# Woven gate and output products shared out by VectorE's scan columns, in a streaming encoder layer

## The chip, the cores and the metric

The kernel runs on one core of a Trainium2 chip. The metric is the device time of one execution in microseconds. Before the change the median of three runs is 1422.21 us (1421.07 to 1425.15).

## What is computed

One layer of a hybrid encoder, for a prompt of 2048 frames and a sample of 32 frames, model width 1024. Each frame is normalised and projected to eight parts; a stick-breaking attention over 8 heads of width 64 and a sliding-window attention give two halves of 512; each half is multiplied by the SiLU of its gate, and the whole goes through an output projection and is added to the input. All in float32. The parts that matter here, from the reference:

```python
z = rms_norm(x, norm_g) @ w_in            # split into sb_q, sb_k, sb_v, sb_gate, win_q, win_k, win_v, win_gate

def stick_breaking(q, k, v, q_pos, k_pos):
    z = jnp.einsum('bqhd,bkhd->bhqk', q, k).astype(jnp.float32) * (HEAD_DIM ** -0.5)
    mask = k_pos[None, :] < q_pos[:, None]
    log_keep = jnp.where(mask, jax.nn.log_sigmoid(-z), 0.0)
    after = lax.cumsum(log_keep, axis=3, reverse=True) - log_keep
    w = jnp.where(mask, jnp.exp(jax.nn.log_sigmoid(z) + after), 0.0)
    return jnp.einsum('bhqk,bkhd->bqhd', w.astype(v.dtype), v)

mixed = jnp.concatenate([sb_o.reshape(B, T, SB_WIDTH) * jax.nn.silu(sb_gate),
                         win_o.reshape(B, T, WIN_WIDTH) * jax.nn.silu(win_gate)], axis=-1)
return x + mixed @ w_out
```

The weights of the stick-breaking attention are sigmoid(z) times the product of sigmoid(-z) over all later allowed keys. That product is a running product, for which VectorE's scan is used.

## The kernel before

A front stage (up to some 640 us) does the norms, the projections but for most of the gates, and the window attention. Then comes the stage that matters here, `stick_breaking_stage`. It runs through slots c from -24 to 355, and every engine has its own loop over the slots, with semaphores between them.

The attention has 320 slots, 0 to 319, four to a unit. A unit is a query block q of 512 frames (four of them), a head h and a key block; head h of block q has q+1 units, first the diagonal one. A slot is 128 queries (or, in the second half of the work, 128 keys) of a unit. In a diagonal unit slot j scores only 128*(j+1) keys; in all others 512. So a head has 4 slots in block 0, 8 in block 1, 12 in block 2 and 16 in block 3, and the blocks begin at slots 0, 32, 96 and 192.

In slot c each engine does its part of different steps of the pipeline:

- TensorE, in this order: four transposes of the weights of slot c (`turn`, L2209, tile c_turn; fewer in a diagonal unit); the scores of slot c+8 (`front`, L2197 and L2198, and L2200 for the mask; tile c_score, two banks); the woven products of the slot; and the mixing product of slot c-3 with the values (`mix`, L2222 and L2223, tile c_o).
- ScalarE: the high part of the turned weights (`back_hi`, L2054), two sigmoids of the scores of slot c+8 (`sigmoids`, L2043 keep and L2046 take), then what the woven pieces want (L2071, L2080), weight splits (L1434), and the high part of the gated mix (L2091).
- VectorE: the scan of slot c+7 (`scan`, L2126), the low part of the turned weights (`back_lo`, L2134), then the low part of the gated mix (L2160), the SiLU product (L2145) or the residual (L2153).
- GpSimd: the weights of slot c+5 (`weigh`, L2016), the gating of the mixed rows (L2023), the low parts of the woven weights (L1440).

The scores of a slot wait until the scan of two slots before has been done, since there are two banks. The mixing products of all slots of a head accumulate in one bank, c_o, which is the only one. After a head's last one, in the fourth slot of the next head, `finish` empties it: ScalarE copies its upper half (L2059), ahead of its other work of that slot, and VectorE adds the lower half (L2139), behind its scan and ahead of `back_lo`. The first mixing product of the next head (L2222), which stands at the end of TensorE's work of the same slot, waits for that addition.

The woven products are the rest of the gate projection (GATE pieces) and the output projection (OUT pieces), with transposes of the output to rows (ROWS pieces, L2257). A GATE or OUT piece has 8 atoms, each a set of three products (L2242, L2243, L2244; high by high, high by low, low by high) with 512 columns, or 272 in the pieces of frames 0 to 543; a ROWS piece is one atom of four transposes. A piece belongs to a phase. Phase 0 fills slots -24 to 1, phase 1 slots 2 to 91, phase 2 slots 92 to 191, phase 3 slots 192 to 317, and the last one slots 328 to 349 (`FILL_SPAN`). `flow_pieces` (L1349 and after) gives each atom a slot: the atoms of a phase, each at its cost (0.00135 us a column, 0.44 for rows), are laid evenly over its slots. A weight chunk is used by one or two pieces; the slots of its splits on ScalarE and GpSimd (`HI_SLOTS`, `LO_SLOTS`) and the loads of the raw weights follow from the slot in which the chunk two before begins. What follows a piece (sigmoid, SiLU, store, copy, residual) is done in the slot in which the piece ends or one or two after it.

Of the kernel before, what the change touches and what calls it, by code (L numbers as in the profile page):

```python
# [18 lines left out]
P = 128  # L19
# [6 lines left out]
SB = 512  # L26
NSB = T // SB
QB = SB // P
# [1276 lines left out]
SB_SLOTS = PHASE_START[NSB]  # L1305
# [21 lines left out]
UNITS = []  # L1327
# [21 lines left out]
def flow_pieces():  # L1349

    pieces, chunk = [], 0
    halves = lambda b: [(0, 272), (272, 272)] if b == 0 else [(0, SB)]

    def add(kind, phase, b, m, first=0, cols=0):
        pieces.append(Piece(len(pieces), kind, phase, b, m, first, cols, chunk))

    for phase in range(PHASES):  # L1360
        if phase < NSB:
            for m in range(DT):
                for first, cols in halves(phase):
                    add(GATE, phase, phase, m, first, cols)
                chunk += 1
        if phase:
            for m in range(DT):
                for first, cols in halves(phase - 1):
                    add(OUT, phase, phase - 1, m, first, cols)
                    if m and first == 0:  # L1370
                        add(ROWS, phase, phase - 1, m - 1)
                chunk += 1
            add(ROWS, phase, phase - 1, DT - 1)
            if phase == 1:
                for half in range(2):
                    add(SROWS, phase, phase - 1, half)
    for p in pieces[:EARLY]:
        p.slots = [SLOT_0] * p.atoms
    last = [p for p in pieces if p.phase == NSB and p.kind == OUT][:2]
    for p, slot in zip(last, LAST_OUTS):  # L1380
        p.slots = [slot] * (DT - 1) + [LAST_ATOMS]
    for phase, (lo, hi) in FILL_SPAN.items():
        mine = [p for p in pieces[EARLY:] if p.phase == phase and p not in last]
        total, done = sum(p.cost * p.atoms for p in mine), 0.0
        for p in mine:
            for _ in range(p.atoms):
                p.slots.append(lo + int(done * (hi - lo) / total))
                done += p.cost
    return pieces


class FlowWeights:
# [4 lines left out]
    def __init__(self, nc, s, ctx):  # L1397
        sem = lambda name: ctx.enter_context(nc.semaphore(f"f_{name}"))
        self.w_raw, self.w_hi, self.w_lo = [s.weights.raw], list(s.weights.hi), list(s.weights.lo)
        self.w_in = [sem(f"w_in{n}") for n in range(2)]  # L1400
        self.w_hi_ready, self.w_lo_ready, self.flow_ready = sem("w_hi_ready"), sem("w_lo_ready"), sem("flow_ready")
        self.pieces = flow_pieces()
        chunks = {}
        for p in self.pieces:
            if p.kind in (GATE, OUT):
                chunks.setdefault(p.chunk, p)
        self.chunks = [chunks[j] for j in range(len(chunks))]
# [961 lines left out]
```

## Time and profile before

| what | us |
|---|---|
| median of three runs | 1422.21 |
| profiled execution | 1422.19 |
| its span in the trace | 1420.4 |
| TensorE busy | 1358.3 (96%) |
| VectorE busy | 1032.8 (73%) |
| ScalarE busy | 896.0 (63%) |
| GpSimd busy | 596.4 (42%) |
| mean granted clock of TensorE | 0.996 of 2.4 GHz |

The engines are named PE (TensorE matmul), PEld (TensorE weight load), DVE (VectorE), ACT (ScalarE), POOL (GpSimd) and SP (the queue that issues DMAs). Products on TensorE are pipelined: each is shown with a length of some 0.4 us, but the next one starts 0.23 us after it. So a stretch of time in which TensorE does nothing is best read from start to start. In time, slot 0 begins at about 662 us, block 1 at 735, slot 92 at 872, block 3 at 1099, and the last transposes of slot 319 are at 1362.

### The profile page before, as it was taken

What the parts mean: (1) busy time and instruction counts of PE and PEld (TensorE: products, weight loads), DVE (VectorE), ACT (ScalarE), POOL (GpSimd) and SP (SyncE); (2) the same over time, 40 slices, a digit from 0 to 9 for tenths busy, and PEclk for the clock granted to TensorE, in tenths of its full rate; (3) what the DMA queues carried; (4) which work ended last, traced back from release to release, by engine and by line L of the source; (5) the groups of instructions that cost most, each with busy time, mean ns of one, the idle gap of its engine ahead of it and who ended that gap; (6) DMA issues with size and microseconds to landing.
All of it is one profiled execution on the core that took longest, in us unless ns stands there. A gap on an engine that the chain in (4) does not pass through costs nothing.

```text
span 1420.4 us, 23663 instructions
## 1 busy us (share of the span) xinstructions
PE 1358.3 (96%) x7794; PEld 1155.6 (81%) x7794; DVE 1032.8 (73%) x1468; ACT 896.0 (63%) x1975; POOL 596.4 (42%) x540
## 2 busy tenths in 40 slices
PE   6999999999999999998999999999999999999988
PEld 5788877888888888888878998777888887788767
DVE  4667776676786676454787778888878998888941
ACT  6643444555555455335777777777777888788831
POOL 4120011101102003234577565776565786665842
PEclk9999999999999999999999999999999999999999
DMA  8126765646555555587789866655765655445644
GB/s 285 40 98 230 276 219 170 175 131 164 160 161 153 149 153 157 164 266 215 218 255 256 243 163 183 205 175 172 221 178 160 200 167 154 139 124 153 190 122 119
DMA packets 267536, 254.39 MB, mean 179 GB/s; under 512 B 22448, under 2 KB 198184, under 8 KB 266648
## 3 DMA queue, kind: packets, MB, share of 16 engines
q1 hardware_dynamic: 267416, 252.88, 60.0%
q8 instruction: 64, 1.05, 0.3%
q14 instruction: 56, 0.46, 0.1%
HBM read 165.84 MB, written 87.16 MB: 178 GB/s over the span
## 4 chain that ended last, share of the span: by engine, by line
PE 47%; issue 2%; DMA 2%; POOL 2%; DVE 2%; SPq 2%; ACT 1%; POOLq 0%; DVEq 0%; ACTq 0%
PE c_turn L2209 8%; PE bank L2242 7%; PE bank L2243 7%; PE bank L2244 7%; PE c_o L2222 4%; PE c_score L2197 4%; PE c_score L2198 4%; PE c_o L2223 4%; PE bank L2257 1%; DMA gateT<-c_part 1%; POOL c_weight L2016 1%; PE c_score L2200 1%; DVE f_kept L2126 1%; DMA c_o_in<-oT 1%; SPq L1473 0%
## 5 line engine op out<-in xcount | busy, mean ns | idle before, releaser
L2016 POOL TENSOR_TENSOR c_weight<-cache_k_rows,f_kept 128x512 f32<-128x512 f32 (+2 forms) x320 | 307.2, 978 | 143.3 <-PE c_turn L2209 121.7
L104 PE MATMUL bank<-XH,w_w_hi 128*128 128x512 f32 (+1 forms) x736 | 277.0, 376 | 2.1 <-POOL w_w_lo L76 1.5
L2126 DVE TENSOR_TENSOR_SCAN f_kept<-f_keep,f_kept,c_score 128x513 f32<-128x513 f32 x192 | 245.4, 1278 | 26.8 <-ACT cache_k_rows L2046 15.1
L106 PE MATMUL bank<-XH,w_w_lo 128*128 128x512 f32 (+1 forms) x736 | 258.6, 351 | 0.0
L105 PE MATMUL bank<-XL,w_w_hi 128*128 128x512 f32 (+1 forms) x736 | 257.9, 350 | 0.0
L2054 ACT ACTIVATE c_w_hi<-c_turn 128x512 fp32r<-128x512 f32 (+1 forms) x320 | 171.7, 537 | 123.8 <-PE c_turn L2209 121.5
L2134 DVE TENSOR_TENSOR c_w_lo<-c_turn,c_w_hi 128x512 fp32r<-128x512 f32 (+1 forms) x320 | 191.6, 599 | 60.9 <-ACT c_w_hi L2054 58.5
L2043 ACT ACTIVATE f_keep<-c_score 128x512 f32<-128x512 f32 (+2 forms) x320 | 170.6, 533 | 13.0 <-PE c_score L2200 6.8
L2046 ACT ACTIVATE cache_k_rows<-c_score 128x512 f32<-128x512 f32 (+2 forms) x320 | 173.0, 541 | 0.2 <-POOL c_weight L2016 0.2
L2209 PE MATMUL c_turn<-ident,c_weight 128*128 128x128 f32 x1088 | 171.6, 273 | 0.1
L2209 PEld LDWEIGHTS c_turn<-ident,c_weight 128*128 128x128 f32 x1088 | 134.2, 140 | 29.8 <-DVE c_w_lo L2134 1.3
L104 PEld LDWEIGHTS bank<-XH,w_w_hi 128*128 128x128 f32 x736 | 139.7, 190 | 20.8 <-issue 3.4
L106 PEld LDWEIGHTS bank<-XH,w_w_lo 128*128 128x128 f32 x736 | 139.4, 189 | 18.4
L105 PEld LDWEIGHTS bank<-XL,w_w_hi 128*128 128x128 f32 x736 | 140.0, 190 | 16.7 <-issue 3.4
L2197 PE MATMUL c_score<-f_k,f_q 128*128 128x512 f32 (+2 forms) x320 | 142.1, 444 | 8.6 <-DVE f_kept L2126 8.5
L76 POOL TENSOR_TENSOR w_w_lo<-w_w_raw,w_w_hi 128x1024 fp32r<-128x1024 f32 x17 | 41.9, 2462 | 247.8 <-ACT w_w_hi L71 247.5
L2222 PE MATMUL c_o<-c_w_hi,f_v 128*128 128x512 f32 (+1 forms) x320 | 118.7, 371 | 11.9 <-issue 11.3
L2126 DVE TENSOR_TENSOR_SCAN f_kept<-f_keep,c_score 128x128 f32<-128x128 f32 (+3 forms) x128 | 104.5, 816 | 24.7 <-ACT cache_k_rows L2046 17.6
L2198 PE MATMUL c_score<-f_k,f_q 128*128 128x512 f32 (+2 forms) x320 | 117.5, 367 | 0.0
L2223 PE MATMUL c_o<-c_w_lo,f_v 128*128 128x512 f32 (+1 forms) x320 | 117.2, 366 | 0.0
L514 DVE RECIPROCAL a_root<-a_root 128x512 f32<-128x512 f32 (+1 forms) x25 | 68.7, 2748 | 37.0 <-ACT a_root L367 37.0
L1138 DVE TENSOR_TENSOR b_pt_lo<-b_pt,b_pt_hi 128x512 fp32r<-128x512 f32 x64 | 44.0, 688 | 64.4 <-ACT b_pt_hi L1029 64.3
(263 smaller groups left out, 2966.2 us busy)
## 6 DMA issues: line engine op xcount, KB each, us to landing
f_k<-k_parts SPq DMA_DIRECT2D x80, 256.0 KB, 3.9
f_v<-v_parts SPq DMA_DIRECT2D x80, 256.0 KB, 2.7
w_w_raw<-in_w_in SPq DMA_DIRECT2D x34, 512.0 KB, 4.5
f_q<-q_parts SPq DMA_DIRECT2D x64, 256.0 KB, 4.9
v_parts<-b_vpart SPq DMA_DIRECT2D x16, 512.0 KB, 3.5
c_gate_in<-gateT SPq DMA_DIRECT2D x32, 256.0 KB, 3.5
c_o_in<-oT SPq DMA_DIRECT2D x32, 256.0 KB, 4.1
f_w_raw<-in_w_out SPq DMA_DIRECT2D x16, 512.0 KB, 4.6
```

Source lines behind the costliest of these rows:

```text
L104: pe.matmul(out, w.hi[n][:, dt, :], xh, start=(dt == 0), stop=False)
L105: pe.matmul(out, w.hi[n][:, dt, :], xl, start=False, stop=False)
L106: last = pe.matmul(out, w.lo[n][:, dt, :], xh, start=False, stop=(dt == DT - 1))
L2016: pool.tensor_tensor(weight[:, u.number % 2, j, 0:n], take[:, j, 0:n], kept[:, j, 1:n + 1], ALU.mult).then_inc(weighted, 1)
L2046: act.activation(take[:, j, 0:n], score[c % 2][:, 0:n], ACT.Sigmoid, scale=SCALE)\
L2126: dve.tensor_tensor_scan(kept[:, j, down], keep[:, c % 2, down], score[c % 2][:, 0:1].to_broadcast([P, n]), above, ALU.mult, ALU.bypass).t ...
L2134: dve.tensor_tensor(w_lo[n][:, cols], turn_ps[c % 2][:, cols], f32(w_hi[n][:, cols]), ALU.subtract).then_inc(lo_ready, 1)
L2197: pe.matmul(out, flow.q[u.e][:, 0, P * j:P * j + P], keys, start=True, stop=False)
L2198: last = pe.matmul(out, flow.q[u.e][:, 1, P * j:P * j + P], keys, start=False, stop=not u.diagonal)
L2209: last = pe.transpose(turn_ps[c % 2][:, j * P:(j + 1) * P], weight[:, u.number % 2, j, n * P:(n + 1) * P], s.ident[:])
L2222: pe.matmul(o_ps[:, cols], v, w_hi[n][:, cols], start=(u.diagonal and n == 0), stop=False)
L2223: pe.matmul(o_ps[:, cols], v, w_lo[n][:, cols], start=False, stop=(u.last and n == QB - 1)).then_inc(mixed, 1)
```

## The change

The atoms of phases 1, 2 and 3 are no longer laid evenly over the slots of their phase. A new function `slot_rooms` gives each slot a room. For slot c it takes the columns that VectorE scans there (those of slot c+7) and the columns of its subtraction (those of slot c), at 0.0025 and 0.00135 us a column, as the need; and what TensorE has of its own in the slot (scores of slot c+8, mixing product of slot c-3, transposes of slot c, 0.09 us besides). All needs are scaled by one pace so that the phase's total fits, a slot's own work is taken off, and what is left, at least zero, is its room. The atoms then fill the rooms in their old order. In the other phases the rooms are all equal, as before. Nothing else is edited; no atom is added, left out or done in another order.

```diff
     for phase, (lo, hi) in FILL_SPAN.items():
         mine = [p for p in pieces[EARLY:] if p.phase == phase and p not in last]
         total, done = sum(p.cost * p.atoms for p in mine), 0.0
+        rooms = slot_rooms(lo, hi, total) if 1 <= phase < NSB else [total / (hi - lo)] * (hi - lo)
+        slot, filled = lo, rooms[0]
         for p in mine:
             for _ in range(p.atoms):
-                p.slots.append(lo + int(done * (hi - lo) / total))
+                while done >= filled and slot < hi - 1:
+                    slot += 1
+                    filled += rooms[slot - lo]
+                p.slots.append(slot)
                 done += p.cost
     return pieces
+
+
+def slot_rooms(lo, hi, total):
+    def cols(c):
+        if not 0 <= c < SB_SLOTS:
+            return 0, 0, 0
+        u, j = UNITS[c // QB], c % QB
+        return u.width(j), SB - P * j if u.diagonal else SB, (QB - j if u.diagonal else QB)
+
+    need, own = [], []
+    for c in range(lo, hi):
+        scan, low = cols(c + 7)[0], cols(c)[1]
+        need.append(0.0025 * scan + 0.00135 * low)
+        own.append(0.00045 * 2 * (cols(c + 8)[0] + cols(c - 3)[1]) + 0.108 * cols(c)[2] + 0.09)
+    pace = (total + sum(own)) / sum(need)
+    rooms = [max(0.0, pace * a - b) for a, b in zip(need, own)]
+    scale = total / sum(rooms)
+    return [scale * r for r in rooms]
```

Worked out, the atoms of some slots before and after (a head of each block; h marks atoms of 272 columns, r a piece of transposes):

| slots | before | after |
|---|---|---|
| 2, 3 (block 0) | 2, 2 | 2, 0 |
| 4 to 7 (block 0) | 1, 2, 1, 2 | 3, 1, 1, 0 |
| 16 to 19 (block 0) | 2, 1, 2, 1 | 3, 1, 1, 0 |
| 56 to 63 (block 1) | 3h, 2h+r, 3h, 2h, 3h, 3h, 3h, 2h+r | 5h, 1h, 0, 2h, 3h+r, 4h, 5h, 4h |
| 108 to 119 (block 2) | 1, 1, 2, 1, 1, 2, 1, 1, 2, 1, 1, 2 | 2, 1, 1, 1, 3, 0, 1, 1, 2, 1, 2, 1 |
| 240 to 255 (block 3) | 1, 1, 1, 1, 1, 2, then ten times 1 | 1, 1, 1, 1, 1, 1, 2, 1, 2, 0, 0, 1, 1, 1, 2, 1 |
| 312 to 317 (block 3) | 1, 2, 1, 1, r, r | 2r, 0, 0, 0, 0, 0 |

## Rows read from the trace of the kernel before

**Rows 1.** The page, busy time, share of the span and instructions of each engine.
```profile
PE 1358.3 (96%) x7794; PEld 1155.6 (81%) x7794; DVE 1032.8 (73%) x1468; ACT 896.0 (63%) x1975; POOL 596.4 (42%) x540
```
**Rows 2.** Busy times by stretch, blocks 0 and 3: length, engines, clock, DMA share, GB/s.
```profile
662.00:735.00 73.00, 70.22 (x406) 59.60 (x405) 56.06 (x83) 53.93 (x128) 47.13 (x49) 1.00 0.78 228
...
1099.00:1352.00 253.00, 245.43 (x1338) 202.93 (x1336) 228.64 (x278) 210.89 (x430) 177.57 (x165) 1.00 0.56 162
```
**Rows 3.** TensorE's waits, 640 to 1360 us: us in total, times, longest.
```profile
PE c_o L2222 <- issue: 11.3, 18, 1.3
PE c_score L2197 <- DVE f_kept L2126: 8.5, 9, 2.7
```
**Rows 4.** Timeline, end of a head in block 0, slots 14 and 15.
```profile
692.05 0.42 PE L2197 MATMUL c_score<-f_k,f_q 128*128 128x384 f32 x1
...
693.70 0.95 DVE L2126 TENSOR_TENSOR_SCAN f_kept<-f_keep,c_score 128x384 f32<-128x384 f32 x1 [0.53 <-ACT cache_k_rows L2046]
...
694.13 0.45 PE L2242 MATMUL bank<-f_hi,w_w_hi 128*128 128x512 f32 x1
694.16 0.60 ACT L2059 ACTIVATE c_o_sum<-c_o 64x512 f32<-64x512 f32 x1
...
694.79 0.68 DVE L2139 TENSOR_TENSOR c_o_sum<-c_o,c_o_sum 64x512 f32<-64x512 f32 x1
...
695.34 0.40 PE L2244 MATMUL bank<-f_hi,w_w_lo 128*128 128x512 f32 x1
...
695.57 0.47 PE L2222 MATMUL c_o<-c_w_hi,f_v 128*128 128x512 f32 x1
```
**Rows 5.** Timeline, end of a head before block 3, slots 194 and 195.
```profile
1103.18 0.48 PE L2197 MATMUL c_score<-f_k,f_q 128*128 128x512 f32 x1
...
1105.11 1.28 DVE L2126 TENSOR_TENSOR_SCAN f_kept<-f_keep,f_kept,c_score 128x513 f32<-128x513 f32 x1 [0.25 <-issue]
...
1105.94 0.39 PE L2244 MATMUL bank<-f_hi,w_w_lo 128*128 128x512 f32 x1
...
1107.20 0.47 PE L2222 MATMUL c_o<-c_w_hi,f_v 128*128 128x512 f32 x1 [0.87 <-issue]
```
**Rows 6.** Timeline, end of a head in block 1, slots 58 and 59.
```profile
793.26 0.42 PE L2197 MATMUL c_score<-f_k,f_q 128*128 128x384 f32 x1
...
796.45 0.29 PE L2242 MATMUL bank<-XH,w_w_hi 128*128 128x272 f32 x1
...
796.70 0.29 PE L2244 MATMUL bank<-XH,w_w_lo 128*128 128x272 f32 x1
...
797.00 0.47 PE L2222 MATMUL c_o<-c_w_hi,f_v 128*128 128x512 f32 x1
```
**Rows 7.** Timeline, the two longest waits for a scan after slot 0.
```profile
729.27 0.48 PE L2197 MATMUL c_score<-f_k,f_q 128*128 128x512 f32 x1 [1.56 <-DVE f_kept L2126]
...
932.54 0.47 PE L2197 MATMUL c_score<-f_k,f_q 128*128 128x512 f32 x1 [1.41 <-DVE f_kept L2126]
```
**Rows 8.** Timeline, ScalarE: half a weight split, a copy, a short sigmoid.
```profile
1183.05 0.67 ACT L1434 ACTIVATE f_w_hi<-w_w_raw 128x512 fp32r<-128x512 f32 x1
1183.66 0.60 ACT L2054 ACTIVATE c_w_hi<-c_turn 128x512 fp32r<-128x512 f32 x1
...
1186.19 0.38 ACT L2043 ACTIVATE f_keep<-c_score 128x256 f32<-128x256 f32 x1
```
**Rows 9.** Timeline, transposes of slots 313 and 319.
```profile
1352.08 0.66 PE L2209 MATMUL c_turn<-ident,c_weight 128*128 128x128 f32 x4
...
1362.37 0.65 PE L2209 MATMUL c_turn<-ident,c_weight 128*128 128x128 f32 x4
```
**Rows 10.** Waits before slot 0 in the timeline, and busy times after the second.
```profile
645.19 0.41 PE L2197 MATMUL c_score<-f_k,f_q 128*128 128x384 f32 x1 [0.68 <-DVE f_kept L2126]
...
650.07 0.77 PE L2197 MATMUL c_score<-f_k,f_q 128*128 128x512 f32 x1 [2.67 <-DVE f_kept L2126]
...
649.91:653.32 3.41, 3.25 (x13) 3.09 (x14) 2.03 (x4) 2.20 (x4) 0.00 (x0) 0.51 0.37 100
```

## The prediction

> **What bounds the kernel now.** I read the totals first, then the stretches of the attention stage, then the waits of TensorE, and last the timeline around each wait. The totals give TensorE 96% busy and VectorE 73% [rows 1]. By stretch, the first and the last of the four query blocks keep TensorE 96 and 97% busy, VectorE 77 and 90% [rows 2]; the two between them lie between, but for TensorE's 99% in block 1. So although VectorE is the second engine, it isn't the bound: the products of a slot follow one another every 0.23 to 0.24 us (six start from 694.13 to 695.34 in [rows 4]), and the sum of all of them is fixed by the reference. Moving products from one slot to another changes nothing of that sum. What can change is only the time in which TensorE stands still, and the waits name two kinds of it [rows 3]. One is the first mixing product of a head (c_o, L2222, "issue"), 11.3 us in 18 waits. The other is a score product (L2197) that waits for a scan of VectorE, 8.5 us in 9 waits, of which 3.3 us (0.68 and 2.67, [rows 10]) lie before slot 0, where the change does nothing. The change is aimed at the second kind, of which 5.1 us are left to gain; the first kind is the one to watch.
>
> The first kind has a clear chain. There is one accumulator bank, c_o. The mixing product of the next head may only start when ScalarE has copied the upper half out (L2059) and VectorE has added it to the lower half (L2139). On VectorE that addition is queued behind the scan of the same slot, which waits for ScalarE's sigmoids (L2046) of the scores of the slot before. I measure from the start of that score product to the start of the mixing product. For query block 0: scores 692.05, scan 693.70 to 694.65, addition 694.79 to 695.47, mixing product 695.57 [rows 4]. Without the 0.1 by which ScalarE's copy (694.16 to 694.76) was late there, that is 3.4 us. From block 2 on the scan has 513 columns and the chain is 4.0 us: 1103.18 to 1107.20, with the scan from 1105.11 [rows 5]. What TensorE has to do in that time decides whether it waits: two slots' scores, transposes and mixing products, 1.6 us (1.4 in block 0, whose mixing products are narrower), and the woven products of those two slots, 0.69 us for a set of three with 512 columns (0.23 each) and 0.375 for one with 272 (three by 0.125, 796.45 to 796.70 in [rows 6]).
>
> **The change part by part.** It adds no instruction and takes none away; only the slots of the woven products in phases 1, 2 and 3 move (slots 2 to 317), and with them their copies, multiplications and stores, which follow a piece's end, and the weight splits, which follow a chunk's start. I worked the new slots out from the formula and the list of pieces. In a diagonal unit, where scans are short, slots get few products, and slots of full scans more. Four sums follow.
>
> Block 0 (slots 2 to 31): a head has four slots, which get 3, 1, 1, 0 sets of products where they had 2, 1, 2, 1 or 1, 2, 1, 2. The last of the four is the one in which the chain ends. TensorE is ready for the mixing product 2.06 us after the scores (694.13 less 692.05, one set in the slot before and none in this one) [rows 4], the chain takes 3.4: a wait of 1.35 us for each of the six heads with slots 7 to 27, 8.1 us. Slot 3 has two sets in the slot before, so ScalarE's copy starts later; the path from the last mixing product of the head before (copy 0.60, addition 0.68 [rows 4], and the steps between engines, 1.6 us) sets the end: 0.9 us. Before, this kind cost some 1.8 us in the eight heads (0.3 in slots 19, 23 and 27, 0.9 in slot 31). Together +7.2 us.
>
> Block 1 (slots 32 to 91): eight slots to a head, and in the two that cover the chain now two or three sets of 272 columns each: 793.26 to 797.00 is 3.74 us, of which TensorE works all but 0.17 [rows 6]. After the change these two slots hold 0 and one 512 set (slot 43), one and one small set (51, 75, 83 and one like it with 0 and two, 59), one and two (67), one and one large (35), none and one group of transposes (91). Ready after 1.6 us plus these, against 3.4: waits of 1.1, 1.1 four times, 0.7, 0.65 and 1.4, 8.1 us. Before: 1.3. So +6.8 us.
>
> Block 2: twelve slots to a head. Five heads that had 2+1 sets (or two sets and transposes) in the two slots get 1+1, and one comes out a little better. The wait is 1.03 us with 1+1 (4.02 less 2.99: 1103.18 to 1106.17) [rows 5] and 0.3 to 0.7 with 2+1: +2.0 us. Block 3: six of the eight heads have 1+1 before and after, one gains and one loses, so -0.1. The four give +15.9 us.
>
> What the change may gain: the waits for scans, 5.1 us from slot 0 on [rows 3]. The two longest, 1.56 and 1.41 us [rows 7], end stretches in which ScalarE waited for a product that waited for a DMA, and VectorE had run out of copies to subtract; more room in slots of full scans helps VectorE to catch up, the late DMA stays. Between 0 and 5.1 gained, I take half, -2.6. The end: rows and products of slots 313 to 317 move to 312 and before, so slots 313 to 319 are no longer stretched by them. They take 10.3 us now (1352.08 to 1362.37) with 3.6 us of moved work in them [rows 9]; what remains runs at the pace of transpose, ScalarE copy and VectorE subtraction, two slots in 2.1 us, so about 6 us for six slots: -0.7 us.
>
> Slots without products are new: 24 outside block 0, in which TensorE needs 1.2 to 1.3 us. ScalarE needs 0.60 for its copy and some 0.38 for each of two sigmoids, 1.1 to 1.4 us with their overlap, and 0.67 more where half a weight split falls there [rows 8]; the two buffers of each step leave it a slot of slack. I cost it at nothing, since these slots follow one of 2.5 us in which the engines catch up, but up to 0.6 us in half of them, 7 us, if that cover is gone. Weight splits come at least one slot before their use; only chunk 15 has so little, nothing or 0.5 us.
>
> The sum: 15.9 - 2.6 - 0.7 = +12.6 us on the profiled execution's 1422.19 us (span 1420.4), which is the median of the runs (1422.21) too: 1434.8 us.
>
> A rule bears on this. The Trainium skill (Perfetto Trace Analysis, Optimization Strategy) says that the same gap, repeating on the engine that should be saturated, can mean that there isn't enough SBUF or PSUM for the next tile. The trace agrees: the gap comes once a head, at the one bank c_o. By that rule no sharing out by scans removes it.
>
> **The rivals.** (A) The scan is what holds TensorE more often than the waits say, and a slot with few products lets ScalarE and VectorE run ahead, so that the head's addition comes early. For it: VectorE is 90% busy in block 3 [rows 2]. Against it: the chain starts at TensorE's own score product, so nothing can be earlier than 3.4 us after it. All 5.1 us of scan waits and 0.7 at the end gone, and the chain no longer than its cover: 1416.4 us. This is the one on the other side; it decides if the chain from scores to mixing product is under 2.1 us in block 0. (B) The chain is shorter in emptier slots, so that its waits add 6 us, and all scan waits go: 6 - 5.1 - 0.7, 1422.4, no change. (C) The chain waits as forecast, and ScalarE falls behind in the empty slots: +7, and no scan wait saved, +2.6: 1444.4. (D) The clock. After a standstill of 2.67 us TensorE's granted clock was 0.51, the lower level of 1.2 GHz, for 3.4 us [rows 10], and that costs about 1.7 us. After 1.56 us of standstill [rows 7] it stayed at 2.4 GHz. If the fourteen new waits of 1.1 to 1.4 us each brought one such fall, it would be +24: 1459. The Trainium skill (TensorE: Matmul & The Clock Gate, Part 1) says that activity lifts the throttle and that an array that has stood idle falls back to the half rate; by that rule short waits between busy slots cost no clock, and the trace agrees.
>
> **How the numbers follow.** Forecast, 0.73: 1434.8, in itself 1428 to 1441. A 0.06, B 0.09, C 0.10, D 0.02. The range has to leave out no more than 2 in 10: it takes in the forecast with its tails and half of C, up to 1444, and below it reaches to 1427, where scan waits all go and the chain waits come 3 us short. A measurement can tell about 0.3%, 4.3 us. Slower by more: forecast, C and D less a little, 0.84; within it 0.10; faster 0.06.
>
> **What would show it.** In the profile after: c_o L2222 waits rise from 11 to about 25 us, most of the rise in blocks 0 and 1; each head of block 0 has a mixing product 3.4 us after its scores; L2197's waits for scans fall from 8.5 to about 6; the sum of the start-to-start times of the products is as before; the granted clock stays at 1.00. The prediction is wrong if the c_o waits stay at 11 (then A or B), or if score products or transposes wait in the empty slots for ScalarE (then C).

## The result, and the profile after

| what | before | after |
|---|---|---|
| median of the runs, us | 1422.86 (1421.07 to 1425.15, 4 runs) | 1438.53 (1437.85 to 1438.94, 4 runs) |
| ratio, 95% interval | | 1.0109 (1.0091 to 1.0126) |
| profiled execution, its span | 1422.19, 1420.4 | 1437.85, 1436.1 |

The change makes the kernel 15.7 us slower. The lines below L1393 stand 28 further down now: the turn is L2237, the score product L2225, the scan L2154, the mixing product L2250, its bank's copy L2087 and addition L2167.

The page of the kernel after, busy time, share of the span and instructions of each engine, answers to [rows 1]:

```profile
PE 1360.2 (95%) x7794; PEld 1157.0 (81%) x7794; DVE 1034.5 (72%) x1468; ACT 894.1 (62%) x1975; POOL 594.3 (41%) x540
```

The same instructions with the same work; what grew is the time in which TensorE stands still. Its waits from 640 to 1380 us (total, times, longest) answer to [rows 3]:

```profile
PE c_o L2250 <- issue: 29.7, 30, 2.3
PE c_score L2225 <- DVE f_kept L2154: 5.2, 4, 3.0
PE c_turn L2237 <- DVE c_w_lo L2162: 2.1, 2, 1.9
```

The first mixing product of a head waits 30 times in the attention stage, which has 31 changes of head, and for 29.7 us in total; before it was 18 times and 11.3 us. The scan waits fell as meant: only 1.5 of the 5.2 us lie behind slot 0 (3.7 us are the two before it), where there were 5.1. So the change saves 3.6 us of the waits that it aims at and adds 18.4 us of the other kind. The view counts only the time behind the shown end of the product before; read from start to start each of these waits is some 0.17 us longer, small ones appear that it does not list, and the c_o waits of the 31 changes of head come to 16.7 us before and 34.9 us after, which is +18.2. The turn's wait for 1.9 us is at 1377 us, in the last slots of all.

By block the view splits the c_o waits so (limits where the blocks begin in either trace; the forecast's differences are worked out from start to start, which changes them by 0.2 us at most):

| block | before | after | difference | forecast |
|---|---|---|---|---|
| 0 | 0.7 | 8.5 | +7.8 | +7.2 |
| 1 | 0.2 | 7.2 | +7.0 | +6.8 |
| 2 | 3.4 | 5.5 | +2.1 | +2.0 |
| 3 | 7.1 | 8.6 | +1.5 | -0.1 |

Timeline of the kernel after, the end of a head in block 0, slots 14 and 15; it answers to [rows 4]:

```profile
691.59 0.42 PE L2225 MATMUL c_score<-f_k,f_q 128*128 128x384 f32 x1
...
692.60 0.39 PE L2272 MATMUL bank<-f_hi,w_w_lo 128*128 128x512 f32 x1
...
693.05 0.48 PE L2225 MATMUL c_score<-f_k,f_q 128*128 128x512 f32 x1
693.20 0.59 ACT L2087 ACTIVATE c_o_sum<-c_o 64x512 f32<-64x512 f32 x1
693.26 0.94 DVE L2154 TENSOR_TENSOR_SCAN f_kept<-f_keep,c_score 128x384 f32<-128x384 f32 x1
...
693.60 0.22 PE L2228 MATMUL c_score<-causal_r,ident_r 128*128 128x128 f32 x1
...
694.23 0.68 DVE L2167 TENSOR_TENSOR c_o_sum<-c_o,c_o_sum 64x512 f32<-64x512 f32 x1
695.01 0.47 PE L2250 MATMUL c_o<-c_w_hi,f_v 128*128 128x512 f32 x1 [1.19 <-issue]
```

This is the chain of the forecast: from the scores at 691.59 to the mixing product at 695.01 it is 3.42 us, as before. ScalarE's copy is done at 693.79, early; the addition starts 0.03 us after the scan. TensorE has one woven set in slot 14 and none in slot 15, starts its mask product at 693.60 and then stands still. The next product follows 0.06 us after such a mask product where nothing waits (692.02 and 692.08), so the standstill from start to start is 695.01 - 693.60 - 0.06 = 1.35 us, the forecast's number.

One head of block 0 had more. Timeline, slots 26 and 27:

```profile
718.44 0.42 PE L2225 MATMUL c_score<-f_k,f_q 128*128 128x384 f32 x1
...
719.98 1.34 DVE L2188 TENSOR_TENSOR XL<-c_o_in,XH 128x544 fp32r<-128x544 f32 x1
...
721.24 0.94 DVE L2154 TENSOR_TENSOR_SCAN f_kept<-f_keep,c_score 128x384 f32<-128x384 f32 x1
...
723.00 0.47 PE L2250 MATMUL c_o<-c_w_hi,f_v 128*128 128x512 f32 x1 [2.33 <-issue]
```

Here the subtraction of the gated mix (L2188) of the slot before, which VectorE does ahead of this scan, ran late and for 1.34 us, and the chain was 4.56 us long (718.44 to 723.00). The shortest of this line takes 0.68 us; GpSimd's split of a weight ran beside this one from 719.44 to 720.73, but no run tests whether that made it long. After this wait TensorE's clock fell, and busy time of the stretch (length, PE, PEld, DVE, ACT, POOL, clock, DMA share, GB/s) shows the lower level of 1.2 GHz:

```profile
723.66:727.08 3.42, 3.42 (x12) 2.84 (x11) 3.16 (x5) 2.29 (x4) 1.38 (x3) 0.50 1.07 360
```

That is rival D once, not fourteen times, for about half of 3.42 us.

In block 3 the chain is longer in some heads. Timeline, slots 290 and 291:

```profile
1321.20 0.48 PE L2225 MATMUL c_score<-f_k,f_q 128*128 128x512 f32 x1
...
1323.06 0.68 DVE L2181 TENSOR_TENSOR c_res<-bank,c_res 128x512 f32<-128x512 f32 x1
...
1323.65 1.27 DVE L2154 TENSOR_TENSOR_SCAN f_kept<-f_keep,f_kept,c_score 128x513 f32<-128x513 f32 x1
...
1325.74 0.47 PE L2250 MATMUL c_o<-c_w_hi,f_v 128*128 128x512 f32 x1 [1.37 <-issue]
```

The residual addition of a woven piece (L2181) now falls ahead of the scan in the very slot where the chain ends, and the chain is 4.54 us instead of 4.02 [rows 5]. Three heads (slots 275, 291, 307) are late in this way: they wait 1.37, 1.37 and 1.26 us, where they waited 0.60, 0.87 and 0.87 before. That it is the residual addition is new, but not that a VectorE operation stands ahead of this scan. Timeline of the kernel before, slots 226 and 227:

```profile
1169.56 0.48 PE L2197 MATMUL c_score<-f_k,f_q 128*128 128x512 f32 x1
...
1171.16 1.52 DVE L2160 TENSOR_TENSOR XL<-c_o_in,XH 128x512 fp32r<-128x512 f32 x1
...
1172.60 1.27 DVE L2126 TENSOR_TENSOR_SCAN f_kept<-f_keep,f_kept,c_score 128x513 f32<-128x513 f32 x1
...
1174.68 0.47 PE L2222 MATMUL c_o<-c_w_hi,f_v 128*128 128x512 f32 x1 [1.27 <-issue]
```

The chain was 5.12 us there, with three sets in the two slots. After the change the same head has 4.29 us.

The slots without products show a small price too. Timeline of the kernel after, the start of slot 251, behind slots 249 and 250, which have no woven product:

```profile
1237.14 0.60 PE L2237 MATMUL c_turn<-ident,c_weight 128*128 128x128 f32 x4
1237.27 0.50 ACT L2074 ACTIVATE cache_k_rows<-c_score 128x384 f32<-128x384 f32 x1
...
1237.82 0.47 PE L2225 MATMUL c_score<-f_k,f_q 128*128 128x512 f32 x1
```

The score product starts 0.68 us after the transposes, where 0.36 us is usual (1235.77 and 1236.13), and just behind ScalarE's second sigmoid (1237.77). The same 0.33 us stands in slots 251, 267, 283 and 299, 1.3 us in all; the waits view lists none of it.

### The profile page after: what moved, and what is told of

Its sections match the earlier page's. It is cut to its first block, busy times and chain, and to the rows that moved or that the text cites. A ratio compares the mean times of both kernels' runs of the same rounds, so it can differ in the third digit from the quotient of the medians.

```text
span 1436.1 us, 23663 instructions
## 1 busy us (share of the span) xinstructions
PE 1360.2 (95%) x7794; PEld 1157.0 (81%) x7794; DVE 1034.5 (72%) x1468; ACT 894.1 (62%) x1975; POOL 594.3 (41%) x540
## 4 chain that ended last, share of the span: by engine, by line
PE 50%; issue 3%; SPq 1%; DMA 1%; ACT 1%; DVE 1%; POOL 1%; ACTq 0%; POOLq 0%; DVEq 0%
PE c_turn L2237 8%; PE bank L2270 8%; PE bank L2271 8%; PE bank L2272 8%; PE c_o L2250 5%; PE c_score L2225 5%; PE c_score L2226 4%; PE c_o L2251 4%; PE bank L2285 1%; DMA gateT<-c_part 1%; PE c_score L2228 1%; SPq L1501 0%; DMA w_w_raw<-in_w_in 0%; POOL c_weight L2044 0%; DVE s_kept L1675 0%
## 5 line engine op out<-in xcount | busy, mean ns | idle before, releaser
L2154 DVE TENSOR_TENSOR_SCAN f_kept<-f_keep,f_kept,c_score 128x513 f32<-128x513 f32 x192 | 245.5, 1279 | 34.3 <-ACT cache_k_rows L2074 20.4
L2237 PE MATMUL c_turn<-ident,c_weight 128*128 128x128 f32 x1088 | 172.0, 273 | 2.2 <-DVE c_w_lo L2162 2.1
L2237 PEld LDWEIGHTS c_turn<-ident,c_weight 128*128 128x128 f32 x1088 | 134.2, 140 | 32.3 <-POOL c_weight L2044 2.4
L2250 PE MATMUL c_o<-c_w_hi,f_v 128*128 128x512 f32 (+1 forms) x320 | 120.1, 375 | 29.7 <-issue 29.7
L2225 PE MATMUL c_score<-f_k,f_q 128*128 128x512 f32 (+2 forms) x320 | 142.1, 444 | 5.6 <-DVE f_kept L2154 5.2
L2154 DVE TENSOR_TENSOR_SCAN f_kept<-f_keep,c_score 128x128 f32<-128x128 f32 (+3 forms) x128 | 104.3, 814 | 16.4 <-ACT cache_k_rows L2074 9.7
L2250 PEld LDWEIGHTS c_o<-c_w_hi,f_v 128*128 128x128 f32 x320 | 60.1, 188 | 49.8 <-issue 39.8
```

The source lines that it names most:

```text
L2154: dve.tensor_tensor_scan(kept[:, j, down], keep[:, c % 2, down], score[c % 2][:, 0:1].to_broadcast([P, n]), above, ALU.mult, ALU.bypass).t ...
L2225: pe.matmul(out, flow.q[u.e][:, 0, P * j:P * j + P], keys, start=True, stop=False)
L2237: last = pe.transpose(turn_ps[c % 2][:, j * P:(j + 1) * P], weight[:, u.number % 2, j, n * P:(n + 1) * P], s.ident[:])
L2250: pe.matmul(o_ps[:, cols], v, w_hi[n][:, cols], start=(u.diagonal and n == 0), stop=False)
```

## The experiments

Each kernel was compared with the kernel before on the same chip, and differences are taken from that kernel's median there; the medians of before were 1421.72 us (19 runs) beside the first four kernels (the two halves, the swap in the changed kernel, all covers filled), 1422.49 (31 runs) beside the next four (covers kept, the floor, the swap in the kernel before, covers filled in blocks 2 and 3) and 1423.05 (11 runs) beside the last two. For each I give the c_o and scan waits of TensorE from 640 to 1380 us, and where needed the length of a block from the first score product made in its first slot to that of the next block's (slots 0, 32, 92, 192; the last one ends with the last score product of all, in slot 311). For the kernel before these lengths are 72.1, 137.5, 226.6 and 250.0 us, for the kernel after 74.7, 150.1, 225.0 and 257.4, of which 3.5 in the last are the five sets of slots 312 to 315 that moved ahead of its end. The new sharing also moves 4.2 us of woven products from block 0 to block 1 (counted from the slots of the atoms), so those two are best taken together: 209.6 us before, 224.8 after.

**One half of the change at a time: phase 1 only (blocks 0 and 1).**

```diff
-        rooms = slot_rooms(lo, hi, total) if 1 <= phase < NSB else [total / (hi - lo)] * (hi - lo)
+        rooms = slot_rooms(lo, hi, total) if phase == 1 else [total / (hi - lo)] * (hi - lo)
```

> The new sharing in phase 1 alone (slots 2 to 91), phases 2 and 3 even as before. Cover theory (what counts is how many woven products stand in the two slots that end with the first mixing product of a head): nearly all of the change's loss lies here, since the waits of c_o rise by about 15 us in blocks 0 and 1 and by 2 in blocks 2 and 3: 1437 us (1435 to 1439), 1.010 of before. Scan theory (VectorE's columns are the bound, and the sharing helps where VectorE is 84 to 90% busy, in blocks 2 and 3): this kernel is slower than the changed one, 1441 or more.

Measured: 1437.48 us (1437.04 to 1439.19, 4 runs), ratio 1.0109 (1.0088 to 1.0130). c_o waits 26.5 us, scan waits 6.2. Phase 1 alone costs 15.8 us.

**Phases 2 and 3 only (blocks 2 and 3).**

```diff
-        rooms = slot_rooms(lo, hi, total) if 1 <= phase < NSB else [total / (hi - lo)] * (hi - lo)
+        rooms = slot_rooms(lo, hi, total) if 2 <= phase < NSB else [total / (hi - lo)] * (hi - lo)
```

> The new sharing in phases 2 and 3 alone (slots 92 to 317). Cover theory: +2 us of c_o waits, scan waits gained and lost about even: 1425 us (1423 to 1428). Scan theory: faster than before, 1417 to 1420.

Measured: 1425.30 us (1421.49 to 1427.70, 10 runs), ratio 1.0019 (1.0006 to 1.0033), +3.6 us. c_o waits 15.8, scan waits 6.0. So the loss lies where the forecast put it, in the two blocks in which woven products had covered the chain. The two halves add up to 19.4 us and not to 15.7; the intervals are some 2 to 3 us wide to either side, and the traces differ by a fall of TensorE's clock in slot 227 of this kernel (at 1176 us, after a wait of 1.95 us) that the changed kernel has not.

**The covering slots alone are emptied.** This is the sharpest form of the theory. In a diagonal unit the chain runs through its third and fourth slot. Here every slot shares evenly, save those two in each diagonal unit, which get the small rooms of the new sharing. Atoms are whole, so the sets that land in them are not the same in every head.

```diff
     scale = total / sum(rooms)
-    return [scale * r for r in rooms]
+    held = {4 * u.number + n - lo for u in UNITS if u.diagonal for n in (2, 3)}
+    held = {i: scale * rooms[i] for i in held if 0 <= i < hi - lo}
+    share = (total - sum(held.values())) / (hi - lo - len(held))
+    return [held.get(i, share) for i in range(hi - lo)]
```

> The mirror of the kernel with the cover kept: every slot shares evenly as before, save the two covering slots of each diagonal unit of phases 1 to 3, which get just the small rooms that the new sharing gives them. The output is the reference's. Cover theory: this alone brings nearly the whole loss; the waits of the first mixing product are about 30 us and the time is 1436 to 1440, while the waits for the scan stay near the 8.5 us of before. Rival (emptying these slots hurts only together with the rest of the new sharing): under 1430.

Measured: 1437.23 us (1435.04 to 1437.47, 4 runs), ratio 1.0095 (1.0074 to 1.0117). TensorE's waits of this kernel:

```profile
PE c_o L2253 <- issue: 28.9, 31, 1.9
PE c_score L2228 <- DVE f_kept L2157: 6.3, 6, 3.0
```

Emptying these two slots a head brings 14.2 us of the 15.7. That the totals come so close is in part chance. By block the c_o waits are 4.0, 6.9, 7.8 and 10.1 us, where the changed kernel has 8.5, 7.2, 5.5 and 8.6: in block 0 five of the six heads keep one set in the fourth slot, and in block 3 three heads (195, 211, 275) have none there. Head by head this is the better proof. From start to start a head of block 0 with one set and one waits 0.6 to 0.7 us, and the one with one and none (slot 23) 1.35; in block 3 it is 1.04 us with one and one, and 1.73 with one and none. Each set taken out costs its own 0.69 us.

**The covering slots alone are kept.** The mirror: the new sharing everywhere, but the same two slots keep the even share.

```diff
-    scale = total / sum(rooms)
-    return [scale * r for r in rooms]
+    share = total / (hi - lo)
+    held = {4 * u.number + n - lo for u in UNITS if u.diagonal for n in (2, 3)}
+    held = {i for i in held if 0 <= i < hi - lo}
+    scale = (total - share * len(held)) / sum(r for i, r in enumerate(rooms) if i not in held)
+    return [share if i in held else scale * r for i, r in enumerate(rooms)]
```

> The new sharing everywhere except in the two slots between the last scan of a head's diagonal unit and its first mixing product (the third and fourth slot of each diagonal unit), which keep the even share they had before. The output is the reference's. Cover theory (what the change costs is the products it took out of just these two slots): the waits of the first mixing product fall from 29.7 us back to about 13, and the time from 1438 to about 1423 (1420 to 1427). Rival (the cost lies in the slots with few or no products elsewhere, or in woven products that end late): the time stays at 1432 or more whatever the waits of the mixing product do.

Measured: 1425.69 us (1420.03 to 1429.94, 10 runs), ratio 1.0021 (1.0002 to 1.0039). TensorE's waits:

```profile
PE c_o L2253 <- issue: 15.1, 20, 1.7
PE c_score L2228 <- DVE f_kept L2157: 5.6, 4, 2.7
```

Beside the kernel before on its chip this one is 3.2 us slower, so 12.5 of the 15.7 us are gone. Scan waits stay as low as after the change, so its good side needs no emptied cover. Block 2 is now shorter than before the change (222.8 us); blocks 0 and 1 together are 1.2 us longer (70.7 and 140.1, with 2.0 us of products moved from the one to the other), and block 3 is longer by 3.5 (257.0, or 253.5 without the moved work). There the c_o waits are 9.2 us: the residual addition still stands ahead of the scan in slots 275, 291 and 307, with chains of 4.54 us. So the new sharing of the other slots gains in block 2 and loses in block 3.

**A floor under the rooms of blocks 2 and 3.** It fills most of the empty slots (7 stay empty before slot 312, where there were 18); phase 1 is even.

```diff
-    rooms = [max(0.0, pace * a - b) for a, b in zip(need, own)]
+    rooms = [max(0.7, pace * a - b) for a, b in zip(need, own)]
```

> The new sharing in blocks 2 and 3 alone, with a floor of 0.7 us under the room of a slot, so that the slots of blocks 2 and 3 that stood nearly empty get products again; blocks 0 and 1 share evenly. The output is the reference's. Empty-slot theory: the waits for the scan in block 3 that the new sharing brought (3.3 us in six slots) go, and the time is 1421 to 1423, against 1425.3 without the floor. Rival (only the waits of the mixing product, which stay at about 16 us here, separate this sharing from the even one): 1425 to 1426.

Measured: 1425.16 us (1419.48 to 1428.04, 10 runs), ratio 1.0011 (0.9992 to 1.0029); c_o waits 17.3, scan waits 5.6. Beside the kernel before it is +2.7 us, and without the floor it was +3.6: no difference that can be told. (The floor also puts products back into slots 312 to 317, so the work there moves back to the end.) It isn't a pure test: the c_o waits are 1.5 us longer than without the floor, among others because the covering slot 307 is one of the seven empty ones, and could hide a gain of that size. A price as large as rival C's (7 us for 24 slots, so some 5 for these 18) isn't seen; one as small as the 1.3 us of late score products in the trace after could not be. The empty slots of block 1 were not tried by themselves.

**VectorE's order in the changed kernel: the addition ahead of the scan.**

```diff
-                if 0 <= c + 7 < SB_SLOTS:
-                    scan(c + 7)
                 number, n = divmod(c, QB)
                 if n == 3 and 1 <= number <= len(UNITS) and UNITS[number - 1].last:
                     finish(UNITS[number - 1])
+                if 0 <= c + 7 < SB_SLOTS:
+                    scan(c + 7)
```

> The changed kernel with one swap on VectorE: the addition that empties c_o stands ahead of the scan of its slot, not behind it. Cover theory: the chain then starts at the last mixing product of the head (1.6 us from its end), 3.0 instead of 3.4 in blocks 0 and 1 and 3.3 instead of 4.0 in blocks 2 and 3; 14 us less waiting at c_o, some of it back as score products that wait for the delayed scan: 1426 us (1420 to 1432). If the scan itself is what binds, its delay of 0.6 to 1.2 us a head comes back in full and the time stays at 1438 or rises.

Measured: 1435.03 us (1434.36 to 1435.79, 4 runs), ratio 1.0089 (1.0072 to 1.0106). The waits, and the same head of block 0 as above (slots 14 and 15):

```profile
PE c_o L2250 <- issue: 17.7, 29, 1.3
PE c_score L2225 <- DVE f_kept L2154: 5.5, 4, 3.3
PE c_score L2225 <- issue: 2.8, 16, 0.2
```

```profile
693.45 0.42 PE L2225 MATMUL c_score<-f_k,f_q 128*128 128x384 f32 x1
...
695.07 0.59 ACT L2087 ACTIVATE c_o_sum<-c_o 64x512 f32<-64x512 f32 x1
...
695.69 0.68 DVE L2167 TENSOR_TENSOR c_o_sum<-c_o,c_o_sum 64x512 f32<-64x512 f32 x1 [0.49 <-ACT c_o_sum L2087]
...
696.40 0.95 DVE L2154 TENSOR_TENSOR_SCAN f_kept<-f_keep,c_score 128x384 f32<-128x384 f32 x1
696.47 0.47 PE L2250 MATMUL c_o<-c_w_hi,f_v 128*128 128x512 f32 x1 [0.79 <-issue]
```

The c_o waits fell by 12 us, and the time by 2.4 (+13.3 beside its own kernel before, where the change has +15.7), where 12 were expected; the two intervals overlap, so even that much isn't certain. The scan did hold the chain, but only by 0.4 us: without it the chain is 3.02 us, and ScalarE's copy, which itself stands behind the two sigmoids, is next. The scan is then later in every such slot, and the scores wait for it. The view understates this: such a score product starts 0.43 us late in 15 heads, of which the view shows 0.18. Summed from start to start less the usual distance of two such products, the score products between slot 0 and slot 311 stand 7 to 8 us longer than in the changed kernel, which is most of the 12.

**The same swap in the kernel before.**

> The kernel before with one swap on VectorE: in each slot the finish of the turned scores is queued ahead of the scan instead of behind it. The output is the reference's. Order theory (the last finish of a diagonal unit stands behind a scan that nobody needs yet): the waits of the first mixing product fall from 11.3 to 4 to 6 us; if nothing came back the time would be about 1416. Give-back theory (as with the new sharing, where the same swap took 12 us off these waits and gave 3.4 us of time): scans now end 0.4 us later, the waits for them rise by 3 us or more, and the time is 1420 to 1423.

(The "finish of the turned scores" is the addition that empties c_o, as in the kernel above.)

Measured: 1425.06 us (1422.42 to 1430.53, 10 runs), ratio 1.0019 (1.0000 to 1.0038). c_o waits 4.6 (from 11.3), scan waits 8.3, and 2.7 more of the score product in 15 small ones. No gain. The profiled execution, at 1422.42, is the lowest of the ten, so it can only show where the gain went, not why the others are longer. Two lines of it, slot 100:

```profile
889.31 0.60 PE L2209 MATMUL c_turn<-ident,c_weight 128*128 128x128 f32 x4
...
890.09 0.30 PE L2197 MATMUL c_score<-f_k,f_q 128*128 128x128 f32 x1 [0.18 <-issue]
```

From start to start it is 0.78 us, where 0.35 is usual. By the same reading over slots 0 to 311 the first mixing products gain 7 us against the kernel before and the score products lose some 9.

**More products in the covering slots, all blocks.** If emptying them costs, filling them should gain. The rooms are used in `flow_pieces` as in the change; only `slot_rooms` is another.

```diff
+def slot_rooms(lo, hi, total):
+    cover = {}
+    for u in UNITS:
+        if u.diagonal and u.number:
+            for c in (4 * u.number + 2, 4 * u.number + 3):
+                if lo <= c < hi:
+                    cover[c] = (1.05, 1.0, 1.3, 1.3)[u.q]
+    rest = (total - sum(cover.values())) / (hi - lo - len(cover))
+    return [cover.get(c, rest) for c in range(lo, hi)]
```

> Even rooms as before, but the two slots of each head that cover the chain (the third and fourth of a diagonal unit) get a fixed larger room of 1.05, 1.0, 1.3, 1.3 us in blocks 0 to 3, the other slots the rest evenly. Cover theory: by the chain of 3.4 or 4.0 us less TensorE's work in it, the c_o waits fall from 12.4 to 2.2 us, so 1412.5 us (1409 to 1418). Scan theory: these are the slots in which VectorE scans least after a diagonal unit, so this goes the wrong way, no gain or slower than before, 1422 to 1428.

Measured: 1421.45 us (1418.80 to 1424.37, 10 runs), ratio 0.9993 (0.9979 to 1.0006). A miss. The c_o waits did go (11.3 to 0.9), but others took their place, above all waits for the scan (8.5 to 12.5; the two bank lines stood in the kernel before too, with 1.7 and 1.9 us):

```profile
PE c_score L2213 <- DVE f_kept L2142: 12.5, 12, 3.5
PE bank L2273 <- ACT c_part L2096: 1.7, 2, 1.2
PE bank L2258 <- DVE f_lo L2176: 1.6, 1, 1.6
PE c_turn L2225 <- DVE c_w_lo L2150: 1.5, 1, 1.5
```

By blocks it is 72.2, 142.0, 222.9 and 247.2 us: blocks 2 and 3 gain 6.5, block 1 loses 4.5. The loss in block 1 has in the main one place, where a moved piece's copy on ScalarE had to wait for the store of the piece before it, with the copy of the turned weights behind it:

```profile
769.80 0.40 ACT L2096 ACTIVATE c_part<-bank 128x272 f32<-128x272 f32 x1 [4.27 <-DMA gateT<-c_part]
770.10 0.59 ACT L2070 ACTIVATE c_w_hi<-c_turn 128x512 fp32r<-128x512 f32 x1
```

TensorE then waited 1.45 us (771.56) and 0.95 us (773.14), and from 773.96 to 777.37 the granted clock was 0.50. Another fall, after a wait of 1.89 us for a scan at 728.77, lies at the end of block 0.

**More products in the covering slots of blocks 2 and 3 only.**

```diff
-        if u.diagonal and u.number:
+        if u.diagonal and u.number and lo > 32:
...
-                    cover[c] = (1.05, 1.0, 1.3, 1.3)[u.q]
+                    cover[c] = 1.2
```

> Even sharing as before, but in blocks 2 and 3 the two covering slots of each diagonal unit get 1.2 us of woven products each and the others a little less; blocks 0 and 1 are untouched. The output is the reference's. Cover theory alone: the waits of the first mixing product fall from 11.3 to about 2 us, nothing else moves much, and the time is about 1414. Refund theory (as where all blocks were covered, what the mixing product gains comes back as waits for VectorE's scan in the slots that got less): scan waits rise from 8.5 to 12 us or more and the time is 1419 to 1422. If it comes out near 1414 the loss of the kernel with all blocks covered lay in block 1, in the copy that waited for a store.

Measured: 1418.20 us (1415.98 to 1422.04, 10 runs), ratio 0.9976 (0.9957 to 0.9994), -4.3 us: between the two expectations. Blocks 71.9, 138.0, 226.6 and 247.5 us: block 1 is as before again, block 3 gains 2.5, block 2 nothing. TensorE's waits in block 2 (881 to 1106 us) in this kernel, and in the kernel before behind it:

```profile
PE c_score L2213 <- DVE f_kept L2142: 4.2, 4, 2.1
PE c_o L2238 <- issue: 0.8, 3, 0.4
```

```profile
PE c_o L2222 <- issue: 3.4, 8, 0.6
PE c_score L2197 <- DVE f_kept L2126: 2.9, 3, 1.4
```

What the mixing product no longer waits for (2.6 us), the scans take back in part (1.3): the slots of full scans have a little less room, and these waits are those that the change had removed. The rest went to the clock: after the longest of these waits, 2.14 us at 934.69, it was 0.52 from 936.0 to 939.4 us, which costs about 1.7 us. The profiled execution took 1421.47 us, more than eight of the ten, so the median of 1418.20 need not have this fall.

**Both together: covers filled, and in block 2 the rest shared by the columns.** Phase 1 is even, block 3 even with 1.2 us in the covering slots, block 2 the new sharing with the same 1.2 us.

```diff
-        rooms = slot_rooms(lo, hi, total) if 1 <= phase < NSB else [total / (hi - lo)] * (hi - lo)
+        rooms = slot_rooms(lo, hi, total) if 2 <= phase < NSB else [total / (hi - lo)] * (hi - lo)
...
-    scale = total / sum(rooms)
-    return [scale * r for r in rooms]
+    covers = {4 * u.number + n - lo for u in UNITS if u.diagonal for n in (2, 3)}
+    covers = {i for i in covers if 0 <= i < hi - lo}
+    if lo == FILL_SPAN[3][0]:
+        rooms = [1.0] * (hi - lo)
+    scale = (total - 1.2 * len(covers)) / sum(r for i, r in enumerate(rooms) if i not in covers)
+    return [1.2 if i in covers else scale * r for i, r in enumerate(rooms)]
```

> A version put together from what the runs so far showed: blocks 0 and 1 share evenly as before; in block 2 the new sharing by scanned columns, except that the two covering slots of each diagonal unit get 1.2 us of products each; in block 3 an even sharing with the same 1.2 us in the covering slots. The output is the reference's. If the cover and the scan are two separate prices that add up, block 2 loses both its waits of the mixing product and its waits for the scan (those at slots 105, 109, 117 and 129, some 5 us) and block 3 its waits of the mixing product: 1412 to 1415, against 1418.2 with the covers alone. If VectorE's columns only move the wait from one slot to another, it is 1418 or more.

Measured: 1412.81 us (1411.20 to 1418.30, 6 runs), ratio 0.9934 (0.9911 to 0.9956). TensorE's waits in block 2:

```profile
PE c_o L2254 <- issue: 0.8, 3, 0.4
PE c_score L2229 <- DVE f_kept L2158: 0.2, 1, 0.2
```

Both kinds of wait are gone from block 2 at once: 219.8 us against 226.6, and 247.7 in block 3 against 250.0. So in block 2 cover and scan are two prices that add up: 3.7 us shorter with filled covers alone (the kernel with all covers filled), 3.8 with the column rule and the covers kept, 6.8 with both. The column rule is right there for the slots that cover nothing. For block 3 that isn't shown: with the covers kept it made that block 3.5 us longer, and this kernel shares it evenly. This kernel is 0.66% faster than the one before and, by the two ratios (0.9934 by 1.0109), 1.7% faster than the changed one.

## Why the prediction was right, point by point

The forecast was 1434.8 us, +12.6; measured were 1438.53 and +15.7, inside the range of 1427 to 1444.

- **The mixing product's chain, blocks 0 to 2** (forecast +7.2, +6.8, +2.0; measured +7.8, +7.0, +2.1). Shown by the waits by block, by the chain of 3.42 us in slot 15, by the 0.69 us of wait for each set taken out, and by the two mirror kernels: emptying two slots a head brings 14.2 us, keeping them gives 12.5 back. Block 0 came out so close with some luck. I had counted 0.9 us for slot 3, where there is no head before and the mixing product follows its neighbour 0.06 us later (667.94 and 668.00); the head whose subtraction ran late (2.33 us of wait, 1.1 more than the others) stands in its place. The eight waits listed for block 1 add up to 8.25 us, not 8.1.
- **Block 3** (forecast -0.1; measured +1.5). This term was sized wrong. I had counted sets only and taken the chain as 4.0 us whatever stands on VectorE; but the ends of pieces moved too, and a residual addition ahead of the scan makes it 4.4 to 4.5 us for three heads. Their waits alone explain it: 0.8, 0.5 and 0.4 us more than before, less 0.1 in slot 227. The trace of before had such a case, the chain of 5.12 us at slot 227, and I had passed over it.
- **Scan waits** (forecast -2.6, between 0 and -5.1; measured -3.6). Both of the long ones went [rows 7], though I had held that the late DMA behind them would stay. Two new ones of 0.88 and 0.62 us came in block 3.
- **The end** (forecast -0.7; measured about -0.6, and that by luck). From the last score product (1348.69 before, 1368.43 after) to the end of the span it is 4.04 us less, of which 3.45 are the five sets that moved. But the way was another: the transposes of slots 313 to 319 were to take about 6 us and took 8.45 (1371.94 to 1380.39), with the wait of 1.95 us for a subtraction at 1377.02; in the kernel before a woven product had waited 1.92 us for a subtraction behind slot 319 (1376.96), and that wait is gone.
- **Empty slots** (forecast 0, up to +7). The floor shows no cost in the time; the trace shows 1.3 us, four score products of block 3 that start 0.33 us late behind two empty slots.
- **The clock** (forecast none; measured once, some 1.7 us). The sum by these sizes, 18.4 - 3.6 - 0.6 + 1.3 + 1.7, is 17.2. The stretch before slot 0 is 1.3 us shorter in the profile after, where the clock did not fall as it had before; that is not the change's. With it the sum is 15.9, and the span grew by 15.7.
- **The rivals.** A needed a chain under 2.1 us in block 0; it was 3.4 to 3.5 in slots 7 to 23 and 4.6 in slot 27. B needed a much shorter chain in emptier slots; in these heads it was 3.42 to 3.52 us, and 3.50 to 3.73 before. C's sign came, score products that wait for ScalarE behind empty slots, but for 1.3 us and not 7; its other half, that no scan wait would be saved, did not come. What no rival had is a VectorE operation that comes at the wrong moment, which cost half a microsecond in three heads.

What I had not thought of ahead of the runs is that both aims can be had. The Trainium skill (Perfetto Trace Analysis, Optimization Strategy) says that the same gap, repeating on the engine that should be saturated, can mean too little SBUF or PSUM for the next tile. The runs limit what follows from that: at the one bank c_o the gap needs no second bank to go, it can be hidden by where the products stand, 29.7 us with empty covers, 0.9 with filled ones.

## What to carry to other kernels

Filler work has two uses, to give a slower engine time and to cover a chain of dependent steps, and a rule that deals it out by the load of one engine takes it from the slots where it covers. Find for each repeated chain the slots that lie between its first and last step, give those their share first, and deal the rest out by load. When filler moves, what its end sets off (copies, additions, stores) moves too; place it as well, and look where it lands in the queue of the engine that the chain runs through.

## What the runs showed of the hardware that was not expected

TensorE's clock does not go by the length of a standstill alone. The same score product waits before slot 0 in every kernel, and its own length shows the clock behind the wait (0.47 to 0.48 us at the upper level, 0.76 to 0.77 at the lower). In the kernel after, and behind it in the last experiment's kernel:

```profile
650.19 0.48 PE L2225 MATMUL c_score<-f_k,f_q 128*128 128x512 f32 x1 [3.03 <-DVE f_kept L2154]
```

```profile
649.34 0.76 PE L2229 MATMUL c_score<-f_k,f_q 128*128 128x512 f32 x1 [2.10 <-DVE f_kept L2158]
```

A wait of 3.03 us left the clock up, one of 2.10 us brought it down, and 2.67 did before the change [rows 10]. In the kernel before with the swap the wait was 2.10 us as well, and the clock stayed up. Over all kernels falls came behind single waits from 1.89 us (covers filled) to 3.59 (covers filled in blocks 2 and 3), once behind two waits of 1.45 and 0.95 us close together, and waits from 1.93 to 3.20 us (both in the kernel with the floor) passed without one. Each fall that I looked at lasted 3.4 us. The standstills of some 1.35 us, one a head and five heads in a row in block 0, brought none. What decides it no run here shows.
